# Half of the output weights' gating on GpSimd, and the feed-forward gate row ahead of the last modulation columns

**Profiler page.** The page is one execution under the profiler, slowest core; times in us unless marked ns, Lnnn a source line. Parts: engine busy times, 40 slices in busy tenths (PEclk is TensorE's granted clock), DMA queues, the critical chain, the costliest instruction groups (busy, mean ns, idle before and its releaser), DMA issues.

```text
span 865.7 us, 10844 instructions
## 1 busy us (share of the span) xinstructions
PE 827.3 (96%) x3752; PEld 387.4 (45%) x3752; DVE 366.3 (42%) x912; ACT 131.6 (15%) x355; POOL 81.5 (9%) x146
## 2 busy tenths in 40 slices
PE   6899999999999999899989999999999999989994
PEld 3584676445333333233338457654433333333331
DVE  2185867456312222122259778827522112212215
ACT  1002234011200000000020115612300000000010
POOL 1000000021110101001023000203101110010000
PEclk9999999999999999999999999999999999999988
DMA  8999994395999999999999999406599999999711
GB/s 350 432 419 432 427 402 183 111 403 206 370 428 424 427 427 425 428 425 427 424 425 425 373 417 417 165 0 269 189 430 425 425 427 425 428 426 428 312 51 48
DMA packets 23409, 304.59 MB, mean 352 GB/s; under 512 B 2720, under 2 KB 3232, under 8 KB 5280
## 3 DMA queue, kind: packets, MB, share of 16 engines
q1 hardware_dynamic: 22752, 303.14, 83.9%
q10 hardware_dynamic: 576, 0.40, 0.1%
HBM read 302.49 MB, written 1.05 MB: 351 GB/s over the span
## 4 chain that ended last, share of the span: by engine, by line
PE 89%; DVE 5%; DMA 3%; ACT 1%; issue 1%; POOL 0%; SPq 0%; DVEq 0%; ACTq 0%
PE ps L1751 25%; PE ps L1759 13%; PE ps L1764 7%; PE ps L1582 7%; PE ps L1553 7%; PE ps L1566 6%; PE ps L1666 6%; DMA ring<-in_ada_w_dram 3%; PE ps L1457 2%; PE ps L1734 2%; PE ps L1773 1%; PE ps L1783 1%; PE ps L1844 1%; PE ps L1615 1%; PE ps L1812 1%; PE ps L1854 1%
## 5 line engine op out<-in xcount | busy, mean ns | idle before, releaser
L1752 PE MATMUL ps<-ring,hT 128*64 128x512 f32 x416 | 184.9, 595 | 0.0
L1751 PE MATMUL ps<-ring,hT 128*64 128x512 f32 x416 | 183.6, 594 | 0.0
L1751 PEld LDWEIGHTS ps<-ring,hT 128*64 128x64 f32 x416 | 55.9, 137 | 114.4 <-issue 114.4
L1258 DVE TENSOR_TENSOR arena<-arena,ps 128x256 f32<-128x256 f32 x32 | 13.5, 421 | 205.3 <-ACT arena L822 107.0
L416 DVE SCALAR_TENSOR_TENSOR spare<-ring,csig,spare 128x512 f32<-128x512 f32 x112 | 86.2, 769 | 3.8
L1759 PE MATMUL ps<-ring,arena 128*64 128x512 f32 x192 | 87.5, 598 | 0.0
L1760 PE MATMUL ps<-ring,arena 128*64 128x512 f32 x192 | 87.5, 598 | 0.0
L1764 PE MATMUL ps<-arena 128*128 128x512 f32 x144 | 66.6, 605 | 3.2 <-DVE arena L1267 3.2
L1553 PE MATMUL ps<-hT,ring 128*128 128x256 f32 x256 | 57.4, 387 | 1.5 <-ACT hT L691 1.5
L1267 DVE TENSOR_TENSOR arena<-ps,gbc 64x512 f32<-64x512 f32 x64 | 43.9, 686 | 29.6 <-PE ps L1760 28.6
L1566 PE MATMUL ps<-ring,hT 128*128 128x512 f32 x128 | 55.9, 594 | 0.0
(11 more groups left out here) (284 smaller groups left out, 1033.3 us busy)
## 6 DMA issues: line engine op xcount, KB each, us to landing
ring<-in_moe_w_gate_dram SPq DMA_DIRECT2D x26, 2048.0 KB, 19.2
ring<-in_moe_w_up_dram SPq DMA_DIRECT2D x26, 2048.0 KB, 17.3
ring<-in_ada_w_dram SPq DMA_DIRECT2D x24, 2048.0 KB, 14.7
ring<-in_moe_w_down_dram SPq DMA_DIRECT2D x24, 2048.0 KB, 18.7
ring<-in_fox_w_in_dram SPq DMA_DIRECT2D x6, 2048.0 KB, 20.8
spare<-in_moe_w_up_dram SPq DMA_DIRECT2D x6, 2048.0 KB, 19.2
stream<-in_moe_w_gate_dram SPq DMA_DIRECT2D x6, 2048.0 KB, 20.1
ring<-in_kv_ada_w_dram SPq DMA_DIRECT2D x4, 2048.0 KB, 15.6
```

The source lines that it names most:

```text
L1751: t.matmul(ps[0:CAP, bank, :], lhs(k), wcols(ng)[:, k, :], start=(k == 0), stop=(k == KC - 1))
L1752: mm = t.matmul(ps[CAP:P, bank, :], lhs(k), wcols(nu)[:, k, :], start=(k == 0), stop=(k == KC - 1))
```

**Timings so far.**

| what | value |
|---|---|
| median of three runs | 866.99 us |
| the profiled execution's own time, its span | 867.51 us, 865.7 us |
| busy over the span: TensorE, VectorE, ScalarE, GpSimd | 96%, 42%, 15%, 9% |
| 535 to 555 us: TensorE, VectorE, GpSimd busy | 19.45, 17.58, 3.24 us |
| 555 to 590 us: TensorE, VectorE, GpSimd busy | 33.87, 15.91, 6.43 us |
| `diff_w_o` (two transfers of 2 MB): issued from 507.94 to 508.75 us, median time to landing | 15.7 us |
| 615 to 740 us (experts): TensorE busy, share of the DMA engines | 125.00 of 125.00 us, 0.98 |

**Reference program.**

```python
def post_norm_residual(x, y, gate, g, b):
    return layer_norm(DEEPNORM_ALPHA * x + (1.0 + gate[:, None, :]) * y, g, b)
...
        mod = ada_params(c, ada_w[l], ada_b[l])
        sh_a, sc_a, g_a, sh_f, sc_f, g_f = jnp.split(mod, 6, axis=-1)
...
            o = diff_attention(q1, q2, k1, k2, v_sh, lam)
            o = o * lax.rsqrt(jnp.mean(jnp.square(o), axis=-1, keepdims=True) + LN_EPS)
            o = o * diff_norm_g[j].astype(f32) * (1.0 - lam_init)
            y = from_heads(o.astype(x.dtype)) @ diff_w_o[j]

        x = post_norm_residual(x, y, g_a, ln_attn_g[l], ln_attn_b[l])

        h = modulate(x, sh_f, sc_f)
        m = grouped_moe(h, router_w, router_b, moe_w_gate[l], moe_w_up[l], moe_w_down[l])
        x = post_norm_residual(x, m, g_f, ln_ffn_g[l], ln_ffn_b[l])
```

**Change tried.** GpSimd multiplies both quarters of the second column half of `diff_w_o`, in its program ahead of the eight per-head factors, once the gate row is there and the weights have landed; VectorE keeps the first column half, in head steps 3 and 4. The order of the feed-forward gate row and the last modulation columns on VectorE is swapped. TensorE's program is the same.

```diff
             gained(1)
+            pool.wait_ge(gr_r, 3)
+            landed(pool, N_WO[1][1])
+            for q in range(2):
+                w = wcols(N_WO[1][1])[:, 4 * q:4 * q + 4, :]
+                g.tensor_tensor(w, w, gbc[:, 0, 512:1024].unsqueeze(1).broadcast_to([P, 4, 512]),
+                                ALU.mult).then_inc(wo_r, 1)
             for hd in range(HD):
                 pool.wait_ge(o_rms, NB * (hd + 1))
...
                 if p < 3:
                     share(6, 3, ((0, 1, 2), (3, 4, 5), (6, 7))[p])
-                elif p < HD - 1:
-                    gate_weights(1, (p - 3) // 2, (p - 3) % 2)
+                elif p < 5:
+                    gate_weights(1, 0, p - 3)
...
             nothing_added()
+            gate_row(3, 5)
             mod_cols(6, 7)
-            gate_row(3, 5)
             fold_cols(4)
             post_norm(2)
```

**After the run.** Change in run time: +0.54%.

The changed kernel takes 871.30 us (median of nine runs, 867.81 to 876.11) against 866.58 us before (864.59 to 869.37): ratio 1.0054, interval 1.0030 to 1.0078, so it is 4.7 us slower where 2.1 us faster was forecast. The profiled execution took 871.23 us, its span is 869.4 us.

What follows compares the result with a forecast made beforehand. TensorE was taken to bound the kernel where the change acts, busy 33.87 of 35.00 us. Gains of 0.7 + 1.4 = 2.1 us, with no cost for GpSimd's work, gave 864.9 us, range 862.4 to 867.6.

Steps and rivals of the forecast that it cites:

- that work on an idle GpSimd costs nothing: GpSimd ahead of the head factors: 9.4 us of multiplies, from near 524 to near 534, without delaying head 0.
- The rival that was named: GpSimd needs 19 us, head 0's factor comes 2 to 3 us late, kernel about 869 us; no chance of its own.
- The two gains: 0.7 us at the output product and 1.4 us at the normalised rows, together 2.1 us, reaching the kernel's end.
- Taking two multiplies off VectorE: At the output product: the 1.19 us wait for weights goes, part returns at head 6's probabilities; 0.7 us gained.
- The earlier gate row: Behind the last modulation columns: gate row runs while VectorE is idle, waits of 0.69 and 0.71 us vanish; 1.4 us gained.

Runs made afterwards that it cites:

- nine and eighteen fillers: Changed kernel with 9 or 18 matmuls, result unread, put in TensorE's program ahead of the last modulation sums: 868.89 us (ratio 1.0033) with 9, 873.12 us (1.0089) with 18.

**Why the prediction was wrong.**

**Main cause.** The changed kernel is 4.7 us slower because GpSimd's new work makes VectorE stand still. While GpSimd runs a multiply of two operands in the on-chip memory, a VectorE instruction that also reads two operands from there doesn't proceed; it ends as GpSimd's instruction ends. Each of the two multiplies, of 5.04 and 4.51 us, caught one short VectorE operation: 4.17 us instead of 0.22 us, for two elements per partition, and 4.55 us instead of 0.35. All that VectorE did next came late: the logits, for which ScalarE waited 8.98 us before it could go on to copy the head's queries, and the products for the last modulation sums, 7.85 us late (539.70 against 530.75, less the 1.10 us by which this execution ran late before). TensorE's sums need both. It stood idle for 7.28 us instead of 0.56 and then ran at 1.2 GHz, so that the work up to the next queries took 5.55 us instead of 3.10. With the move to GpSimd alone the kernel took 1.0100 times the time of before (1.0054 to 1.0147); with the swap alone 0.9971 times (0.9948 to 0.9993). With GpSimd's work cut into eight multiplies the two-element operation took 1.24 us and the kernel 1.0020 times the time of before, so the hold goes by instruction and not by the overlap of the two engines.

The Trainium skill states this contention in "SBUF — State Buffer", section "Who interferes with whom": "A DVE instruction with two SBUF inputs contends with a GpSimd instruction that reads SBUF" (DVE is VectorE, SBUF the on-chip memory), and the one that starts later is blocked for the whole of the other's instruction. The trace agrees: 0.22 us became 4.17 us. Amid the eight short multiplies a reciprocal (one input, 0.15 us) and the masked logits (one of two inputs from PSUM, the memory that matmuls write, 0.26 us) kept their times.

**The step that failed: that work on an idle GpSimd costs nothing.** The prediction noted that GpSimd had been idle for 79.44 us, sized its new work at 9.4 us, asked only whether it would be done before GpSimd's next job, and put no cost of it into its sum. On that it was right: the work took 9.49 us and was over at 536.53, 14.41 us before ScalarE let the first head factor start at 550.95. The length came from a 1024-element multiply of 2.36 us, times four, and held. The start did not: the work was to begin near 524 and end near 534, but the wait for the weights ended only at 527.04; head 0 was not delayed even so. The Trainium skill has nearly the same length in the "GPSIMD Engine Reference", section 3.1: 4497 ns for a two-input operation on 2048 elements, 2293 ns on VectorE; here they took 4505 and 5040 ns, and 2281 to 2289 ns. What was never asked is what VectorE does meanwhile. It spends that stretch on the difference of the two softmaxes and on weighted sums, all with two inputs. And the trace of before held the answer: beside a row multiply of 2.35 us on GpSimd, an operation on 8 elements per partition took 2.16 us, and its twin 0.17 us.

**The rival that was named had the right side and the wrong mechanism.** It let GpSimd take twice as long, the head factors come late and the kernel take about 869 us. GpSimd took the forecast time and no head factor was late by its doing, so that the kernel did land on that side is no credit to the rival's reasoning.

**The two gains were sized right.** Taking two multiplies off VectorE was put at 0.7 us: 1.19 us of waiting for the weights, less what the next turn of probabilities takes back. From the queries behind the stall to the output product TensorE took 19.22 us instead of 20.35, 1.13 us less; to the turn behind it, which now waits 0.38 us for VectorE, 23.27 us instead of 23.89, 0.62 us less. The earlier gate row was put at 1.4 us: from the turn of the modulation columns to the second half of the normalised rows it took 11.11 us instead of 12.56, 1.45 us less, and with the swap alone 1.43 us were gained. The longer stall and the lower clock, 6.71 + 2.45 = 9.16 us, are over four times the sum of the two.

**What stays open.** By the timeline the changed kernel is 7.16 us behind at the second half of the normalised rows, ahead of the router; by the medians it is 4.7 us behind at the end. In the profiled executions 5.2 us of clock were missing in two thin stretches of the expert stage (755 to 780 and 815 to 840 us) before the change and none after it. Other executions fall there or not: the changed kernel's nine runs span from 866.0 us at a mean granted clock of 0.990 to 874.3 us at 0.978. Whether a fall of the clock at the stall spares one in the expert stage is not shown. In three kernels the profiled execution had the lower clock at the stall (the changed one, the move alone, the eight short multiplies), and one of them had it again in those two stretches; four had full clock there (before, the swap alone, nine and eighteen fillers), and three of these had the lower one in those stretches. That is one execution each.

**What to carry to other kernels.**

Work moved to an idle GpSimd is not free for VectorE: look at the instructions that VectorE runs in that stretch, and if they read two operands from on-chip memory, add up to the full length of GpSimd's instruction to each that meets one. Look in the trace for a short operation that took some microseconds in one place; the instruction that ended with it is the one that held it. Follow the hold through the other engines too: here ScalarE's copy came last, and it was late because of VectorE. If the move is wanted all the same, cut it into short instructions, and remember that a stall of some microseconds on TensorE is paid again at the lower clock. Here even the cut move left the kernel no faster than before (1.0020, 0.9998 to 1.0042); of all that was run, only the swap alone was faster (0.9971).

**What the runs showed of the hardware.**

An idle stretch of 4.04 us on TensorE cost as much clock as one of 7.28 us: from the sums to the next queries it took 5.56 and 5.55 us, against 3.10 us at full clock. Back-to-back multiplies on GpSimd give way to a waiting VectorE instruction at each boundary: of VectorE's three in the stretch, the first got through as the first multiply ended, the second as the second ended, and the third ran freely behind it.

The hold goes both ways. The first long multiply began 0.09 us after a VectorE product (526.95 to 527.70) and took 5.04 us, the second 4.51 us; in the run with eighteen fillers neither met a running product by more than 0.1 us, and they took 4.51 and 4.53 us.

Two on-chip operands are not the only case. In the kernel before, beside a row multiply of GpSimd (456.41 to 458.76), a product of one on-chip tensor with a scalar per partition (512 elements) took 2.20 us; elsewhere it takes 0.48 us.

```profile
456.84 2.20 DVE L414 TENSOR_SCALAR spare<-ring,csig 128x512 f32<-128x512 f32 x1
...
466.77 0.48 DVE L414 TENSOR_SCALAR spare<-ring,csig 128x512 f32<-128x512 f32 x1
```

The Trainium skill's "SBUF — State Buffer", section "Who interferes with whom", lists such products (`tensor_scalar`) among the instructions that can take the pair of ports shared with GpSimd, when their operands meet its conditions.
